# A transformer trunk in split fp32: the MLPs' first matrix by seven block products

### Which function is being tuned?

```python
def sq_relu_mlp(h, w_in, w_out):          # w_in 1024 x 4096, w_out 4096 x 1024
    return jnp.square(jax.nn.relu(h @ w_in)) @ w_out

for layer in range(2):
    ...                                   # h += S5(rmsnorm(h)), or h += attention(rmsnorm(h), k, v)
    h = h + sq_relu_mlp(rmsnorm(h, norm_mlp[layer]), w_mlp_in[layer], w_mlp_out[layer])
return rmsnorm(h, norm_final)
```

### What does the change do?

The first 512 hidden features of an MLP stay as four units. The other 3584 become 14 pairs of two hidden tiles. A pair is a 2 x 2 block product: weights in blocks of 4 row tiles x 128 columns, activations in blocks of 4 tiles x 256 tokens. It is formed from seven products with sums of blocks (of weights, S1 to S4; of activations, T1 to T4) and joined from PSUM by VectorE. Output tiles now sum over 4 hidden tiles, not 8, and are placed between the seven products.

```diff
+            def product(p, b, to, x, start=False):
+
+                pe.wait_ge(s_split, 7 * p + (4 if b == S1 else b + 1))
+                for k in range(HK):
+                    w = slice(k * P, (k + 1) * P)
+                    mm(to, s_hi[:, b, w], x(0, k), start=(start and k == 0), stop=False, skip_group_check=True)
+                    mm(to, s_hi[:, b, w], x(1, k), start=False, stop=False, skip_group_check=True)
+                    last = mm(to, s_lo[:, b, w], x(0, k), start=False, stop=(k == HK - 1), skip_group_check=True)
+                last.then_inc(prod_done, 1)
...
+                def step(pp, q, gaps):
+
+                    p = p0 + pp
+                    product(p, A11, x1, of_act(True, left), start=True)
+                    product(p, A12, y_, of_act(False, left), start=True)
+                    pe.wait_ge(joined, 4 + 4 * p - 1)
+                    product(p, A22, w_, of_t(T4), start=True)
+                    if q % 2:
+                        gaps[0]()
+                    pe.wait_ge(joined, 4 + 4 * p)
+                    product(p, S1, z_, of_t(T1), start=True)
+                    if q % 2 == 0:
+                        pe.wait_ge(hid_lo, FB * HK * layer + 2 * pp + HK)
+                        gaps[0]()
...
+                    pe.wait_ge(joined, 4 + 4 * p + 1)
+                    product(p, S2, x1, of_t(T2))
+                    gaps[2 if q % 2 else 1]()
+                    pe.wait_ge(u2_done, p + 1)
+                    product(p, S3, x1, of_t(T3))
+                    gaps[3 if q % 2 else 2]()
+                    pe.wait_ge(joined, 4 + 4 * p + 2)
+                    product(p, S4, z_, of_act(False, right))
```

The weights of a pair come in one transfer of 1 MB, a step ahead. VectorE forms the sums and the lo parts, ScalarE the hi parts:

```diff
+                def sums(n):
+
+                    v.wait_ge(pair_in, 16 * n + 16)
+                    wait(v, s_split, 7 * n)
+                    tt(w_raw[:, 0:4:3, :], w_raw[:, 1:5:3, :], w_raw[:, 3, :].unsqueeze(1).to_broadcast([P, 2, HK * P]), add
+                       ).then_inc(s_sum, 1)
+                    v.wait_ge(s_sum, 3 * n + 1)
+                    tt(raw_blocks(SECOND), w_raw[:, RAW_OF[S1], :], w_raw[:, RAW_OF[A11], :], add).then_inc(s_sum, 1)
+                    v.wait_ge(s_sum, 3 * n + 2)
+                    tt(raw_blocks(LAST), raw_blocks(SECOND), w_raw[:, RAW_OF[A12], :], add).then_inc(s_sum, 1)
+                    v.wait_ge(s_sum, 3 * n + 3)
...
+                def even_step(pp, q):
+
+                    p = p0 + pp
+                    at = HK * ((q // 2 + 1) % 2)
+                    sums(p + 1)
+                    join_11(p)
+                    rest(p + 1, FIRST)
+                    rest(p + 1, FOURTH)
+                    add_out(pp, q, 0)
+                    o_rest(pp, q, 0)
+                    rest(p + 1, SECOND)
+                    add_out(pp, q, 1)
+                    join_22(p)
+                    join_21(p)
+                    relu(p, 0, sum_n, ALU.min)
+                    rest(p + 1, THIRD)
+                    add_out(pp, q, 2)
+                    low(p, 0, sum_n, at)
+                    join_12(p)
+                    relu(p, 1, sum_m, ALU.max)
+                    rest(p + 1, LAST)
+                    low(p, 1, sum_m, at + 1)
+                    o_rest(pp, q, 1)
+                    add_out(pp, q, 3)
```

24 of the 32 output panels (`by_vector`) are split by ScalarE (`o_round`) and VectorE (`o_rest`), and no longer by GpSimd. The squares of the ReLU go from VectorE to ScalarE. The activation sums of a layer are made behind its norm, once, four rounds like this on VectorE with ScalarE's share (`t_his`) between them; TensorE waits for them ahead of the norm's statistics:

```diff
+            def t_blocks(layer, k, g):
+
+                n = 4 * (HK * layer + k)
+                near, far = COLS(g)[:, k:k + 1], COLS(g)[:, k + HK:k + HK + 1]
+                v.wait_ge(b12_done, HK * layer + k + 1)
+                stt(t_raws[T1], h[:, k, left], near, b12, ALU.mult, ALU.subtract).then_inc(t_raw, 1)
+                stt(t_raws[T3], h[:, k + HK, right], far, b12, ALU.mult, ALU.subtract).then_inc(t_raw, 1)
+                v.wait_ge(t_raw, n + 2)
+                stt(t_raws[T2], h[:, k, left], near, t_raws[T3], ALU.mult, ALU.add).then_inc(t_raw, 1)
+                v.wait_ge(t_raw, n + 3)
+                stt(t_raws[T4], h[:, k + HK, left], far, t_raws[T2], ALU.mult, ALU.subtract).then_inc(t_raw, 1)
+                v.wait_ge(t_hi, n // 2 + 1)
+                tt(t_two(T1, 1, k), t_raw13, t_two(T1, 0, k).bitcast(F32), ALU.subtract).then_inc(t_lo, 1)
+                v.wait_ge(t_raw, n + 4)
+                v.wait_ge(t_hi, n // 2 + 2)
+                stt(t_two(T2, 1, k), t_raw24, -1.0, t_two(T2, 0, k).bitcast(F32), ALU.mult, ALU.subtract).then_inc(t_lo, 1)
...
-                paired(base, 0, act, (n_lo, n_lo0 + 1), shift=shift)
+                paired(base, 0, act, (n_lo, n_lo0 + 1), shift=shift, B=vb)
+                pe.wait_ge(t_lo, 2 * HK * (layer + 1))
                 stats(2 * layer)
```

More of the change, by code:

```diff
@@ L19 @@
 FF = 4 * D
-NB_FF = FF // D
+HALF = L // 2
+HK = KT // 2
+FB = FF // (HK * P)
+PAIRS = 2 * (FB - 1)
+N_OUT = FB - 2
 EPS = 1e-5
@@ L40, with by_vector, nth_split @@
 LAM_MAX = -1e-4
+MLP_OUT, MLP_LAST = HK, HK + N_OUT * HK
+MLP_UNITS = MLP_LAST + KT
 U_GLU = 0
-U_MLP = (U_GLU + 2 * KT, U_GLU + 2 * KT + 2 * NB_FF * KT + 4 + 2 * KT)
-U_KV = U_MLP[0] + 2 * NB_FF * KT
+U_MLP = (U_GLU + 2 * KT, U_GLU + 2 * KT + MLP_UNITS + 4 + 2 * KT)
+U_KV = U_MLP[0] + MLP_UNITS
 U_Q = U_KV + 4
 U_O = U_Q + KT
-NU = U_MLP[1] + 2 * NB_FF * KT
-assert U_O + KT == U_MLP[1] and U_GLU == 0
+NU = U_MLP[1] + MLP_UNITS
+assert U_O + KT == U_MLP[1] and U_GLU == 0 and NU % 4 == 0
+OUT_TILES = N_OUT * KT
+B_GLU = 0
+B_MLP = (U_MLP[0], U_MLP[1] + OUT_TILES // 2)
+B_KV, B_Q, B_O = (u + OUT_TILES // 2 for u in (U_KV, U_Q, U_O))
+B_LAST = MLP_LAST + OUT_TILES // 2
+OUT_SPLIT = MLP_OUT + 2
+N_SPLIT = 2 * 2 * N_OUT
+def by_vector(u):
+    return any(base + OUT_SPLIT <= u < base + OUT_SPLIT + N_SPLIT for base in U_MLP)
+def nth_split(u):
+    return sum(by_vector(i) == by_vector(u) for i in range(u))
+A11, A12, S1, A22, S2, S3, S4 = range(7)
+RAW_OF = {A11: 1, A12: 2, S1: 3, A22: 4, S2: 5, S3: 0}
+SUM_OF = {S1: 1, S2: 2, S3: 1, S4: 3}
+FIRST, FOURTH, SECOND, THIRD, LAST = (A11, A12), (S1, A22), (S2,), (S3,), (S4,)
+T1, T3, T2, T4 = range(4)
 PRM = {}
@@ L324, in _, with load, load_pair, load_mlp @@
             sp.dma_start(h[:, H_FIRST:, :], x_d[:, H_FIRST:, :]).then_inc(s_h, 16)
-            for u in range(4, 8):
-                wait(sp, w_split, u - 1)
-                sp.dma_start(raw[:, u % 2, :], panels[u]).then_inc(raw_in[u % 2], 16)
+            def load(first, end):
+                for u in range(first, end):
+                    sp.wait_ge(*split_of(u - 2))
+                    sp.dma_start(raw[:, u % 2, :], panels[u]).then_inc(raw_in[u % 2], 16)
+            def load_pair(n):
+                wait(sp, s_split, 7 * n - 3)
+                sp.dma_start(w_raw[:, 1:5, :].rearrange("p b n -> p (b n)"), pairs[n]).then_inc(pair_in, 16)
+            def load_mlp(layer):
+                base, n0 = U_MLP[layer], PAIRS * layer
+                load(base, base + 1)
+                load_pair(n0)
+                load(base + 1, base + 7)
+                load_pair(n0 + 1)
+                load(base + 7, base + 8)
+                for n in range(2, PAIRS):
+                    load(base + 2 * n + 4, base + 2 * n + 5)
+                    load_pair(n0 + n)
+                    load(base + 2 * n + 5, base + 2 * n + 6)
+                load(base + 2 * PAIRS + 4, base + MLP_UNITS)
+            load(4, U_MLP[0])
             wait(sp, y_lo, KT)
+            wait(sp, unit_done, U_GLU + 2)
+            load_mlp(0)
+            load(U_KV, U_KV + 4)
+            wait(sp, unit_done, U_KV + 1)
             sp.dma_start(mask[:], mask_d).then_inc(s_mask, 16)
[L330 to L334, removed]
+            load(U_Q, U_MLP[1])
+            wait(sp, ot_lo, QUADS * NBLK)
+            load_mlp(1)
             for c in range(2):
@@ L436, in split @@
                                         ).then_inc(w_hi_done, 1)
-                pool.wait_ge(w_hi_done, u + 1)
+                pool.wait_ge(w_hi_done, nth_split(u) + 1)
                 nc.gpsimd.tensor_tensor(w_lo[:, s, :], raw[:, s % 2, :], w_hi[:, s, :].bitcast(F32),
                                         ALU.subtract).then_inc(w_split, 1)
-            split(0, 0)
-            split(1, 1)
+            split(0)
+            split(1)
             wait(pool, p_done, 2 * NO)
             wait(pool, st_done, 2 * NO)
[L445 to L449, removed]
+            for u in range(2, NU):
+                if not by_vector(u):
+                    split(u)
         @block.scalar
@@ L582, in norm_hi, with t_his, s_round @@
                 act_fn(sq_sum if m == 0 else t2[:, m % 2, :], h[:, m, :], ACT.Square).then_inc(sq_tmp, 1)
+            def t_his(layer, k, g):
+                n = 4 * (HK * layer + k)
+                scale = COLS(g)[:, k:k + 1]
+                wait(a, t_lo, n // 2)
+                act_fn(b12, h[:, k, right], ACT.Copy, scale=scale).then_inc(b12_done, 1)
+                a.wait_ge(t_raw, n + 3)
+                act_fn(t_two(T1, 0, k), t_raw13, ACT.Copy).then_inc(t_hi, 1)
+                a.wait_ge(t_raw, n + 4)
+                act_fn(t_two(T2, 0, k), t_raw24, ACT.Copy, scale=-1.0).then_inc(t_hi, 1)
```

(137 more changed lines are left out.)

236 lines of the change are left out of this document (180 added, 56 removed).

### What did one profiled run look like?

One profiled execution on the slowest core, in us unless ns is written; L12 is line 12 of the kernel. 1 busy time (PEld: TensorE's weight loads), 2 busy tenths in 40 slices (PEclk: granted clock), 3 DMA queues, 4 the chain that ended last, 5 costly groups with the idle time before them and its releaser, 6 DMA issues.

```text
span 1048.7 us, 15508 instructions
## 1 busy us (share of the span) xinstructions
PE 1026.1 (98%) x5626; PEld 834.1 (80%) x5626; DVE 557.4 (53%) x645; ACT 229.5 (22%) x512; POOL 693.3 (66%) x568
## 2 busy tenths in 40 slices
PE   9889999999999999999999999999999999999996
PEld 4677888888888888888887666888888888888886
DVE  7993446677317514713854675668751472273125
ACT  7863111211001000101312877221100010010011
POOL 8996866687667666766646330778776676677650
PEclk9899999999999999999999999999999999999999
DMA  6123322232222332233323110233222332223312
GB/s 249 38 44 125 110 103 94 80 121 95 92 94 101 100 100 89 93 100 101 100 81 101 41 59 3 81 117 101 94 93 97 101 100 101 85 95 100 101 61 81
DMA packets 35903, 97.49 MB, mean 93 GB/s; under 512 B 11144, under 2 KB 13704, under 8 KB 35600
## 3 DMA queue, kind: packets, MB, share of 16 engines
q1 hardware_dynamic: 35856, 96.83, 28.0%
HBM read 92.36 MB, written 2.10 MB: 90 GB/s over the span
## 4 chain that ended last, share of the span: by engine, by line
PE 87%; ACT 4%; DVE 4%; issue 2%; SPq 1%; DMA 1%; DVEq 0%; POOL 0%; POOLq 0%
PE ps L1268 24%; PE ps L1270 24%; PE ps L1269 24%; PE ps L1214 2%; PE ps L1216 2%; PE ps L1215 2%; SPq L314 1%; PE ps L1424 1%; PE ps L1399 1%; PE ps L1411 1%; DMA toep<-k_even 1%; ACT s_sb L647 1%; PE ps L1331 1%; PE ps L1330 1%; PE ps L1329 1%
## 5 line engine op out<-in xcount | busy, mean ns | idle before, releaser
L438 POOL TENSOR_TENSOR w_lo<-raw,w_hi 128x1024 fp32r<-128x1024 f32 x164 | 414.4, 2527 | 13.7
L1268 PE MATMUL ps<-hid,w_hi 128*128 128x512 f32 x704 | 275.9, 392 | 0.0
L1269 PE MATMUL ps<-hid,w_hi 128*128 128x512 f32 x704 | 274.2, 389 | 0.0
L1270 PE MATMUL ps<-hid,w_lo 128*128 128x512 f32 x704 | 274.2, 389 | 0.0
L350 POOL TENSOR_TENSOR gate_sb<-gate_sb 128x1 f32<-128x1 f32 x164 | 40.7, 248 | 307.6 <-PE ps L1270 268.4
L1268 PE MATMUL ps<-act,w_hi 128*128 128x512 f32 x464 | 180.7, 389 | 0.0
L1270 PE MATMUL ps<-act,w_lo 128*128 128x512 f32 x464 | 180.6, 389 | 0.0
L1269 PE MATMUL ps<-act,w_hi 128*128 128x512 f32 x464 | 180.6, 389 | 0.0
L435 POOL TENSOR_SCALAR w_hi<-raw 128x1024 fp32r<-128x1024 f32 x164 | 172.1, 1050 | 0.0
L1268 PEld LDWEIGHTS ps<-hid,w_hi 128*128 128x128 f32 x704 | 132.2, 188 | 27.8 <-issue 0.7
L1270 PEld LDWEIGHTS ps<-hid,w_lo 128*128 128x128 f32 x704 | 132.2, 188 | 27.8
(11 more groups left out here) (218 smaller groups left out, 1054.1 us busy)
## 6 DMA issues: line engine op xcount, KB each, us to landing
raw<-panels_in SPq DMA_DIRECT2D x164, 512.0 KB, 3.2
xy<-xu_in SPq DMA_DIRECT2D x4, 512.0 KB, 7.7
out<-h SPq DMA_DIRECT2D x8, 256.0 KB, 2.5
prm<-prm_in SPq DMA_DIRECT2D x1, 1280.0 KB, 6.0
h<-x_rows_in SPq DMA_DIRECT2D x1, 1280.0 KB, 12.8
h<-x_rows_in SPq DMA_DIRECT2D x1, 768.0 KB, 7.4
dd<-dd_in SPq DMA_DIRECT2D x1, 256.0 KB, 5.9
toep<-k_even SPq DMA_DIRECT2D x4, 64.0 KB, 2.4
```

Of the source, the lines that this page charges most:

```text
L438: nc.gpsimd.tensor_tensor(w_lo[:, s, :], raw[:, s % 2, :], w_hi[:, s, :].bitcast(F32), ALU.subtract).then_inc(w_split, 1)
L1268: mm(ps[:, bank, :], w_hi[:, s, w], x[:, 0, k, :], start=(k == 0), stop=False)
L1269: mm(ps[:, bank, :], w_hi[:, s, w], x[:, 1, k, :], start=False, stop=False)
L1270: last = mm(ps[:, bank, :], w_lo[:, s, w], x[:, 0, k, :], start=False, stop=(k == KT - 1))
```

### How fast was the old version?

| | before |
|---|---|
| span of the profiled execution | 1048.7 us |
| its time by the runs | 1050.82 us (median of 3) |
| TensorE busy | 1026.1 us, 98%, 5626 matmuls |
| VectorE busy | 557.4 us, 53% |
| ScalarE busy | 229.5 us, 22% |
| GpSimd busy | 693.3 us, 66% |
| 260 to 330 us (first MLP): TensorE, VectorE, ScalarE, GpSimd busy | 70.0, 24.2, 3.2, 48.0 us |
| 760 to 830 us (second MLP): the same | 70.0, 24.3, 3.2, 47.7 us |
| chain that ended last, share of TensorE | 87% |

### Faster or slower?

Slower: a run takes 1.2% more time than it did.

The changed kernel takes 1063.65 us (median of 4, 1062.43 to 1065.57) for 1050.82 us before: 1.0118 times as long, 95% interval 1.0104 to 1.0133. That is 12.8 us slower, where 8 us faster was forecast. The profiled executions differ alike, 1062.6 us for 1048.7.

What follows compares the result with a forecast made beforehand. TensorE was taken to set the time in both MLPs. Terms of -22.4 + 3 + 1 + 6 + 6 + 2 gave about -4 us, taken as -8: 1043 us, range 1028 to 1058.

Steps and rivals of the forecast that it cites:

- small waits in the loop: In both MLPs' loops, VectorE and ScalarE work fits under TensorE; 3 us allowed in all for small waits.
- first MLP, start: Before the first MLP's statistics: four rounds of activation sums nearly fit beside gated unit pairs, costing 1 us.
- second MLP, start: Before the second MLP's statistics: activation sums, some 4.8 us each, don't fit behind attention's output units; about 6 us.
- The saving of the products: In both MLPs: a pair falls from 10.9 to 10.1 us of TensorE, so 28 pairs give back 22.4 us.
- the forecast's way to a slower kernel: In the loop: VectorE, at 80%, falls behind; 0.8 us a step more makes 1060 us; slower overall 0.25.
- the tails: The tails, a term of the sum: 1 us each, 2 us in all.
- The queue ahead of the first output tile: Each layer: block sums, first weight splits, reciprocal and four first hidden tiles queue on VectorE; 3 us, less if overlapping.
- The last adjustment: Whole kernel: the sum of about -4 us was taken as -8 because chains may overlap better than laid end to end.

### Why was the prediction wrong?

The outcome: 12.8 us slower (1063.65 us for 1050.82) where 1043 us was forecast. The main cause is the work that the change puts on VectorE between the attention's output units and the second MLP: four rounds of activation sums. With those left out alone the kernel took 1050.57 us, 13.1 us less, about as much as the whole loss. What the loops save (20 us by the trace) is used up by this and by the other waits at the MLPs' edges.

By the starts of the same matmuls in both traces the change comes to this. Each MLP's part is what it lost against the 10.1 us that its 14 pairs save.

| | forecast, us | by the traces, us |
|---|---|---|
| the products, with small waits in the loop | -22.4 + 3 = -19.4 | -20.2 |
| first MLP, start | 1 | 0.1 |
| first MLP, first output tile and tail | 3 + 1 = 4 | 7.5 + 5.2 = 12.7 |
| second MLP, start | 6 | 10.8 |
| second MLP, first output tile and tail | 3 + 1 = 4 | 10.4 |
| sum | -4.4 | +13.8 |

- **The saving of the products: right in mechanism, nearly in size.** Predicted was that 256-column matmuls cost 0.120 us and not half of 0.227, so that a pair of hidden tiles saves 0.80 us and 28 pairs 22.4 us. The trace has the 0.120 us again, and 21.04 us for a step (one pair and four half output tiles) that cost 21.76: 0.72 x 28 = 20.2 us. That is within the 3 us allowed for small waits. VectorE at 75% busy never fell behind in the loop; the forecast's way to a slower kernel, VectorE behind in the loop, did not occur, though the kernel is slower.
- **The first step that failed: the price of the second MLP's start.** Predicted were 6 us of waiting for the activation sums. The mechanism was named rightly: with its round of sums a tile of the norm takes VectorE 6.1 to 7.9 us, for 5.44 us of a TensorE output unit, and 4.1 us without the round. The waits themselves were near the forecast (4.5 + 0.8 us in the first unit pair and 0.9 us ahead of the norm's statistics). But the statistics came 8.2 us later behind the attention's first scores than before the change. What the waits leave of these 8.2 us passed at half clock, which lasted 10.2 us here, and VectorE would have made TensorE wait for it anyway: with the waits filled and the clock at 1.00 the statistics came no sooner (140.8 us behind the first scores in both runs). Nor did the lateness end at the statistics, and that the forecast had left out. VectorE made the weights' block sums behind the activation sums and beside GpSimd's splits, in 7.1 us for the 2.6 us that they took alone when moved. That delayed the reciprocal root and with it the first output tile. With the rounds left out the statistics came 8.2 us sooner and the first output tile another 4.6 us sooner.
- **The second step that failed: the tails, 1 us each.** Behind each loop one product waits 2.7 us for a join (VectorE adding up products) that stands behind the next pair's block sums, since the output tile that covers this wait in the loop is missing there. With a half output unit put in its place the kernel took 1060.03 us, 3.6 us less. And behind the first MLP the key unit, the attention's first matmuls, waits 3.6 us. The trace shows why: four output units were half done early, TensorE needs only 2.7 us for each of their second halves, and VectorE, with 4.6 us a tile for the next norm in one chain from 497 us on, ends its eight tiles at 535 us while TensorE is ready at 530. This was not tried alone and is read from the trace only.
- **The clock was no term of the sum at all.** The trace of before has TensorE at full clock from 50 to 1040 us, and from 180 us on no wait of it over 1.1 us; a change that makes waits can make drops too. The profiled execution of the changed kernel had 3.4 + 10.2 + 6.8 + 3.4 = 23.8 us at half clock. At most half of that, 12 us, can be lost time (an estimate: a matmul takes about twice as long there), and much of it is not, as TensorE would else have waited for VectorE. Matmuls that feed nothing, put into five of the waits, kept the clock at 1.00 there, and the kernel took 1061.52 us for 1064.10 us without them, 2.6 us less with ranges that overlap. The Trainium skill, "TensorE: Matmul & The Clock Gate", What's actually happening, states that the clock's gate is set by how busy the array has been of late; by that, the filled waits of these runs agree, and of the unfilled ones some brought a drop and some did not.
- **The queue ahead of the first output tile: 3 us a layer, right as a wait.** The waits are 3.5 and 2.5 us. The second was followed by 6.8 us at half clock, and most of it came from the late start: with the activation sums left out it was 0.4 us. With the reciprocal put ahead of the block sums the first stayed at 3.5 us and the second fell to 0.3 us; the kernel took 1061.17 us, 2.5 us less. In the first MLP VectorE still had one queue, without a pause over 0.5 us, from the statistics to the last of the four first hidden tiles, so the limit there is the queue's length and not its order.
- **The last adjustment.** The terms came to -4 us, and -8 was forecast because chains "may overlap better". Nothing in the rows supported that. The traces show the opposite: starts, first output tiles and tails cost 34 us together, where the terms had 15.

That the saving is real shows when two of the losses are taken out together: without the second layer's activation sums, and with the half unit in place, the kernel took 1045.64 us, 0.9956 of the time before. The part of the computation that is left out there is needed, so this shows what repairs of these two places could give at most, and is not a kernel.

### What carries over to other kernels?

A saving in a loop that is bound by TensorE is paid in full only if nothing waits at the loop's edges: price each edge by the length of the other engine's queue per tile against TensorE's pace per tile, and follow the lateness on to everything that queue does next. Add a price for the clock where a wait of a few microseconds is new in a stage that had none, but a small one where another engine sets the time: here filling five such waits gave back 2.6 us. And where a loop's filler covers a wait, look at the first step that has no filler.

### What did the runs show of the hardware?

- The same block sum of 1,024 columns on VectorE, both inputs in SBUF, took 1.21 us with GpSimd idle and 2.78 us beside a split on GpSimd. The Trainium skill, "SBUF — State Buffer", section "SBUF: two separate sides", states that a VectorE operation with two SBUF inputs and a GpSimd operation that reads SBUF take a pair of ports by an exclusive lock, the loser waiting for the whole instruction. The rows of this case agree, and with work moved off GpSimd VectorE's subtractions in the loop took 0.69 us for 512 columns, where such subtractions took 2.02 us before.
- "Issue" in a list of waits is not proof that an engine fetched code. Here the 2.7 us so named ended 0.10 us behind a VectorE join that the code waits for, was still there with the loop written out, and went when the order was changed.
- The stretches at half clock were not the same in each kernel's profiled execution though the waits were: at the first MLP's first output tile the same 3.5 us wait was followed by none in the changed kernel, by 6.8 us in the one with the loop written out, and by 3.4 us in the one with the root first. Part of the spread of these kernels' times (2.4 to 5.7 us, for 1.9 to 2.5 us of the kernel before) may come from that; no run separates it.
